# Query normalisation moved into the softmax scale, one key pack fewer, and the splits of three output packs moved, in a two-layer S5 and MLA trunk

## The diff under test

The shared keys take two weight packs in place of three: the rotary columns and their swapped copy share one pack, ScalarE copies the halves of the bank crosswise (`swap_halves`, two instructions of 64 partitions), and VectorE's two multiplications with the rotary tables become four of 64 partitions. The query's factor is no longer multiplied into the queries. VectorE adds the two latent squares and a small share of the input's squares; after the values, TensorE sums them with four matmuls of one column, which puts the sums of 128 tokens on 128 partitions; the factor is then a 128 x 4 column set that goes into the softmax as scale and into the negated maximum. The rotary queries are made ahead of the other query parts, ScalarE instead of VectorE reads the latter, and the first score of a head waits for its own inputs only. The splits of output packs 0 to 2 come behind the heads 0 to 2 of the softmax.

```diff
-FFN1A = KVD + 3
+FFN1A = KVD + 2
@@ ScalarE, shared keys
-                if k == 2:
-                    split(KVD, 2)
+            swap_halves(BK[6], BK[5]).then_inc(s_kx, 1)
             split(FFN1A, 0)
@@ ScalarE, queries
-            root(N_DQ)
             for h in range(HEADS):
                 wait_product(act, MK + h)
                 nc.scalar.activation(KN[:, h, :], BK[(MK + h) % 8][:], ACT.Copy).then_inc(s_ev_a, 1)
+            nc.scalar.preload_act_table(ACT.Sqrt)
             split(UKV, 1)
             split(UQ, 0)
-            root(N_CQ, UT)
-            split(UQ, 1)
-            split(UQ, 2)
-            split(UQ, 3)
+            act.wait_ge(s_rcp, N_DQ + 1)
+            nc.scalar.activation(STAT[:, 20:24], STAT[:, 16:20], ACT.Sqrt, scale=QK_SCALE**2).then_inc(s_rstd, 1)
+            nc.scalar.preload_act_table(ACT.Exp)
+            for h in range(HEADS):
+                wait_product(act, MN + h)
+                nc.scalar.activation(QN[:, h, :], BK[(MN + h) % 8][:], ACT.Copy).then_inc(s_ev_a, 1)
...
-                                     scale=QK_SCALE, accum_out=STAT[:, 8 + t:9 + t]).then_inc(s_exp, 1)
+                                     scale=STAT[:, 20 + t:21 + t], accum_out=STAT[:, 8 + t:9 + t]).then_inc(s_exp, 1)
...
+                if h < AHEAD:
+                    split(WO, h - AHEAD)
@@ VectorE, shared keys
-            tt(KR[:], KR[:], COS[:], ALU.mult)
-            link(tt(UT[:], UT[:], SIN[:], ALU.mult))
+            tt(KR[straight, :], KR[straight, :], COS[straight, :], ALU.mult)
+            tt(UT[swapped, :], UT[swapped, :], COS[swapped, :], ALU.mult)
+            tt(KR[swapped, :], KR[swapped, :], SIN[swapped, :], ALU.mult)
+            link(tt(UT[straight, :], UT[straight, :], SIN[straight, :], ALU.mult))
@@ VectorE, queries
-            dve.wait_ge(s_ssq, N_DQ + 1)
-            ts(RSTD[:], BK[MSTAT % 8][:], 1.0 / D, EPS, ALU.mult, ALU.add).then_inc(s_ev_v, 1)
-            dve.wait_ge(s_ev_v, 1)
-            nc.vector.reciprocal(RSTD[:], RSTD[:]).then_inc(s_rcp, 1)
-            dve.wait_ge(s_ssq, N_CQ + 1)
-            ts(UT[:], BK[MCQ % 8][:], 1.0 / 256, None, ALU.mult).then_inc(s_ev_v, 1)
+            dve.wait_ge(s_sum, ADDED[N_DQ])
+            dve.wait_ge(s_cqsq, 1)
+            link(stt(ACC[:], ACC[:], EPS * 256 / D, SQ[:, 0, :], ALU.mult, ALU.add))
+            dve.wait_ge(s_cqsq, 2)
+            tt(SQ[:, 1, :], ACC[:], SQ[:, 1, :], ALU.add).then_inc(s_sq1, 1)
+            split(UKV, 1)
             for m in range(8):
+                if m == 4:
+                    split(UQ, 0)
                 wait_product(dve, MV + m)
                 nc.vector.tensor_copy(VV[:, m // 2, (m % 2) * 512:(m % 2 + 1) * 512], BK[(MV + m) % 8][:]).then_inc(s_ev_v, 1)
-            split(UKV, 1)
-            dve.wait_ge(s_rstd, N_DQ + 1)
-            link(tt(UT[:], UT[:], RSTD[:], ALU.mult))
-            link(tt(UT[:], UT[:], RSTD[:], ALU.mult))
-            link(ts(UT[:], UT[:], EPS, None, ALU.add))
-            nc.vector.reciprocal(UT[:], UT[:]).then_inc(s_rcp, 1)
-            split(UQ, 0)
-            dve.wait_ge(s_rstd, N_CQ + 1)
-            link(tt(UT[:], UT[:], RSTD[:], ALU.mult))
-            tt(COS[:], COS[:], UT[:], ALU.mult)
-            tt(SIN[:], SIN[:], UT[:], ALU.mult)
-            for h in range(HEADS):
-                if h == 4:
-                    split(UQ, 1)
-                wait_product(dve, MN + h)
-                tt(QN[:, h, :], BK[(MN + h) % 8][:], UT[:], ALU.mult).then_inc(s_ev_v, 1)
+            dve.wait_ge(s_ssq, N_DQ + 1)
+            ts(STAT[:, 16:20], BK[MSTAT % 8][:, 0:4], 1.0 / 256, EPS * EPS, ALU.mult, ALU.add).then_inc(s_ev_v, 1)
+            dve.wait_ge(s_ev_v, 9)
+            nc.vector.reciprocal(STAT[:, 16:20], STAT[:, 16:20]).then_inc(s_rcp, 1)
             for q in range(4):
                 ... rotary queries, unchanged
-            split(UQ, 2)
-            split(UQ, 3)
+            dve.wait_ge(s_rstd, N_DQ + 1)
+            ts(STAT[:, 24:28], STAT[:, 20:24], -1.0, None, ALU.mult).then_inc(s_ev_v, 1)
...
-                ts(STAT[:, 4 + t:5 + t], STAT[:, t:t + 1], -QK_SCALE, None, ALU.mult).then_inc(s_max, 1)
+                tt(STAT[:, 4 + t:5 + t], STAT[:, t:t + 1], STAT[:, 24 + t:25 + t], ALU.mult).then_inc(s_max, 1)
...
+                if h < AHEAD:
+                    split(WO, h - AHEAD)
@@ TensorE
-            for q in range(3):
+            for q in range(2):
                 pack(KVD + q)
...
-            pe.wait_ge(s_sum, ADDED[N_DQ])
-            mm(BK[MSTAT][:], ONES[:], ACC[:], start=True, stop=True).then_inc(s_ssq, 1)
...
-            pe.wait_ge(s_cqsum, 1)
-            free(MCQ)
-            mm(BK[MCQ % 8][:], ONES[:], ACC[:], start=True, stop=True).then_inc(s_ssq, 1)
...
+            pe.wait_ge(s_sq1, 1)
+            sums = free(MSTAT)
+            for t in range(4):
+                last = mm(sums[:, t:t + 1], SQ[:, 1, t * P:(t + 1) * P], ONES[:, 0:1], start=(t == 0), stop=True,
+                          skip_group_check=True)
+            last.then_inc(s_ssq, 1)
...
+            for q in range(4):
+                for side in range(2):
+                    product(MR + 2 * q + side, UQ + side, [2 * q, 2 * q + 1], cq)
             for h in range(HEADS):
                 if h % 4 == 0:
-                    pack(UQ + h // 4)
-                product(MN + h, UQ + h // 4, [2 * (h % 4), 2 * (h % 4) + 1], cq)
-            pack(UQ + 3)
-            for q in range(4):
-                for side in range(2):
-                    product(MR + 2 * q + side, UQ + 2 + side, [2 * q, 2 * q + 1], cq)
-            wait_read(pe, MCQ - 1)
-            wait_read(pe, MID - 1)
-            pe.wait_ge(s_qr, HEADS)
+                    pack(UQ + 2 + h // 4)
+                product(MN + h, UQ + 2 + h // 4, [2 * (h % 4), 2 * (h % 4) + 1], cq)
...
             def scores(h, t):
-                if h >= 1:
+                if h == 0:
+                    wait_read(pe, max(m for m in range(MID) if m % 8 <= t or m == MN))
+                    pe.wait_ge(s_qr, 1)
+                else:
                     pe.wait_ge(s_exp, 4 * (h - 1) + t + 1)
+                    pe.wait_ge(s_qr, h + 1)
```

More of the change, by code:

```diff
@@ L90 @@
              (FFN0A2, IN, 6): 5, (FFN0A2, IN, 8): 6, (FFN0A2, IN, 10): 7}
-N_IN0A, N_S5, N_IN0B, N_KV, N_LAT, N_DQ, N_CQ, N_IN1B, N_FINAL = range(9)
+N_IN0A, N_S5, N_IN0B, N_KV, N_LAT, N_DQ, N_IN1B, N_FINAL = range(8)
 SUMS = {N_S5: (0, 0), N_IN0B: (8, 5), N_KV: (16, 12), N_DQ: (24, 19), N_IN1B: (32, 26), N_FINAL: (40, 33)}
@@ L267, in build @@
     s_qr, s_kro, s_rows = sem("q_turned"), sem("k_rope_copied"), sem("mask_rows_loaded")
-    s_cs_hi, s_cs_lo, s_cq_hi, s_cq_lo, s_cqsq, s_cqsum = (sem(n) for n in (
-        "latent_hi", "latent_lo", "cq_hi", "cq_lo", "cq_squared", "cq_squares_added"))
+    s_kx, s_sq1 = sem("k_rope_swapped"), sem("squares_weighted")
+    s_cs_hi, s_cs_lo, s_cq_hi, s_cq_lo, s_cqsq = (sem(n) for n in (
+        "latent_hi", "latent_lo", "cq_hi", "cq_lo", "cq_squared"))
     s_scores, s_max, s_exp, s_p, s_tp, s_pt, s_o, s_o_hi, s_o_lo = (sem(n) for n in (
@@ L322, in op_slot @@
         return SLOT[k % N_SLOTS][:]
[L324 to L328, removed]
+    MQ, MK, MV, MSTAT, MR, MN, MID = 0, 2, 10, 18, 19, 27, 35
+    ENDS = {MQ: DQ + 1, MQ + 1: DQ + 2, MK + 7: UKV + 1, MV + 7: UKV + 2, MR + 6: UQ + 1, MR + 7: UQ + 2,
+            MN + 3: UQ + 3, MN + 7: UQ + 4}
+    INNER = [m for m in range(MID) if m not in ENDS and m != MSTAT]
     def signal(ins, m):
@@ L340, in wait_read @@
     def wait_read(eng, m):
-        if m < MSTAT:
+        if m < MK:
             eng.wait_ge(s_cq_lo, m + 1)
             eng.wait_ge(s_cqsq, m + 1)
-        elif MK <= m < MCQ:
+        elif m < MV:
             eng.wait_ge(s_ev_a, m - MK + 1)
+        elif m >= MN:
+            eng.wait_ge(s_ev_a, HEADS + m - MN + 1)
         else:
-            eng.wait_ge(s_ev_v, [MSTAT, *range(MCQ, MID)].index(m) + 1)
+            eng.wait_ge(s_ev_v, m - MV + 1)
     def wait_kv_read(eng, k):
@@ L355, in wait_kv_read @@
         else:
-            eng.wait_ge(s_used, KVD + 3)
+            eng.wait_ge(s_used, KVD + 2)
     CONSTS = 3
@@ L710, in _ @@
                 pool.dma_start(KRP[par][side, :], mask[1]).then_inc(s_rows, 16)
-            pool.wait_ge(s_cqsq, 2)
-            pool.wait_ge(s_ssq, N_DQ + 1)
-            nc.gpsimd.tensor_tensor(ACC[:], SQ[:, 0, :], SQ[:, 1, :], ALU.add).then_inc(s_cqsum, 1)
             sum_squares(N_IN1B)
@@ L1418, in _ @@
             dve.wait_ge(s_rope, 1)
+            dve.wait_ge(s_kx, 1)
             tt(KR[:], BK[5][:], RSTD[:], ALU.mult)
@@ L1422, in _ @@
             dve.wait_ge(s_cn, 1)
-            tt(KR[:], KR[:], COS[:], ALU.mult)
-            link(tt(UT[:], UT[:], SIN[:], ALU.mult))
+            straight, swapped = slice(0, 64), slice(64, P)
+            tt(KR[straight, :], KR[straight, :], COS[straight, :], ALU.mult)
+            tt(UT[swapped, :], UT[swapped, :], COS[swapped, :], ALU.mult)
```

(39 more changed lines are left out.)

## The program it belongs to

```python
def rms_norm(x, g):
    return x * lax.rsqrt(jnp.mean(x * x, axis=-1, keepdims=True) + EPS) * g      # EPS = 1e-6

def shared_kv(h, cos, sin, kv_in_norm, w_dkv, kv_latent_norm, w_ukv):            # after layer 0
    kv_a = rms_norm(h, kv_in_norm) @ w_dkv               # 1024 -> 128 latent + 64 rotary
    c_kv = rms_norm(kv_a[..., :128], kv_latent_norm)
    k_rope = apply_rope(kv_a[..., 128:], cos, sin)
    kv = (c_kv @ w_ukv).reshape(bsz, seq, 8, 128 + 128)  # k_nope, v of 8 heads
    ...

def mla_attention(h, cos, sin, k, v, w_dq, q_norm, w_uq, w_o):                   # in layer 1
    c_q = rms_norm(h @ w_dq, q_norm)                     # 1024 -> 256
    q = (c_q @ w_uq).reshape(bsz, seq, 8, 128 + 64)
    q = concat([q[..., :128], apply_rope(q[..., 128:], cos, sin)])
    s = einsum('bqhd,bkhd->bhqk', q, k) / sqrt(192)      # block-causal mask, chunks of 64
    return (softmax(s) @ v).reshape(...) @ w_o
```

## Where the time went without the edit

| | |
|---|---|
| time, median of 3 runs | 1831.92 us (1830.62 to 1832.23) |
| profiled execution: time, span | 1830.58 us, 1828.7 us |
| TensorE busy | 98% of the span |
| VectorE, ScalarE, GpSimd busy | 52%, 35%, 17% |
| chain that ended last | TensorE 88%, VectorE 6%, ScalarE 2% |
| splitting one pack: ScalarE, VectorE | 1.06 us, 1.31 us (means) |
| DMA | 114 GB/s mean |

### Profiler output for the unedited kernel

How to read it: one execution, slowest core, us unless ns; L and a number is a source line. 1 busy time by engine, 2 the same in 40 slices (tenths; PEclk the granted TensorE clock), 3 DMA queues, 4 the chain that set the end, 5 groups by cost and what they waited for, 6 DMA issues and landing times.

```text
span 1828.7 us, 21483 instructions
## 1 busy us (share of the span) xinstructions
PE 1793.1 (98%) x8138; PEld 1469.2 (80%) x8138; DVE 946.0 (52%) x1117; ACT 635.0 (35%) x856; POOL 305.4 (17%) x269
## 2 busy tenths in 40 slices
PE   8999999999999999999999999999989999999997
PEld 6878888879888888888888888888766788888886
DVE  7678968647455344433364444333685553444323
ACT  6322232347334233322243333222434442333222
POOL 7884624016014000000000000000100200000000
PEclk9999999999999999999999999999999999999999
DMA  5345544587422322222223222232310233222221
GB/s 202 110 140 159 164 149 147 184 300 266 126 94 93 103 92 97 98 92 103 93 81 112 94 93 102 92 102 94 98 47 1 93 104 102 93 95 100 92 92 47
DMA packets 80833, 207.77 MB, mean 114 GB/s; under 512 B 24032, under 2 KB 34400, under 8 KB 79744
## 3 DMA queue, kind: packets, MB, share of 16 engines
q1 hardware_dynamic: 69520, 190.38, 31.0%
q0 software_dynamic: 2784, 14.29, 2.4%
q10 hardware_dynamic: 8464, 2.20, 0.5%
HBM read 183.77 MB, written 23.07 MB: 113 GB/s over the span
## 4 chain that ended last, share of the span: by engine, by line
PE 88%; DVE 6%; ACT 2%; issue 2%; DMA 1%; ACTq 0%; SPq 0%; DVEq 0%
PE bank L1574 27%; PE bank L1576 27%; PE bank L1575 27%; DVE w_split L1127 1%; PE bank L1876 1%; PE bank L1878 1%; PE bank L1895 1%; ACT w_split L735 1%; PE bank L1747 1%; PE bank L1764 1%; PE bank L1757 1%; PE bank L1644 1%; PE bank L1887 0%; DMA w_raw<-wstream 0%; ACT x_gained L766 0%
## 5 line engine op out<-in xcount | busy, mean ns | idle before, releaser
L1127 DVE TENSOR_TENSOR w_split<-w_raw,w_split 128x1024 fp32r<-128x1024 f32 x299 | 391.7, 1314 | 627.1 <-ACT w_split L735 626.4
L1574 PE MATMUL bank<-h_split,w_split 128*128 128x512 f32 x1512 | 591.7, 391 | 5.4 <-DVE w_split L1127 2.9
L1576 PE MATMUL bank<-h_split,w_split 128*128 128x512 f32 x1512 | 588.4, 389 | 0.0
L1575 PE MATMUL bank<-h_split,w_split 128*128 128x512 f32 x1512 | 588.3, 389 | 0.0
L735 ACT ACTIVATE w_split<-w_raw 128x1024 fp32r<-128x1024 f32 x299 | 315.4, 1059 | 658.9 <-PE bank L1576 644.0
L1574 PEld LDWEIGHTS bank<-h_split,w_split 128*128 128x128 f32 x1512 | 283.8, 188 | 67.3 <-issue 3.3
L1575 PEld LDWEIGHTS bank<-h_split,w_split 128*128 128x128 f32 x1512 | 283.9, 188 | 59.7 <-issue 1.2
L1576 PEld LDWEIGHTS bank<-h_split,w_split 128*128 128x128 f32 x1512 | 283.8, 188 | 59.0
L1574 PE MATMUL bank<-g_split,w_split 128*128 128x512 f32 (+1 forms) x854 | 329.3, 386 | 0.5 <-DVE g_split L1141 0.5
L1576 PE MATMUL bank<-g_split,w_split 128*128 128x512 f32 (+1 forms) x854 | 328.1, 384 | 0.0
L1575 PE MATMUL bank<-g_split,w_split 128*128 128x512 f32 (+1 forms) x854 | 328.0, 384 | 0.0
(11 more groups left out here) (286 smaller groups left out, 1208.3 us busy)
## 6 DMA issues: line engine op xcount, KB each, us to landing
w_raw<-wstream SPq DMA_DIRECT2D x299, 512.0 KB, 3.5
op_slot<-s_ops SPq DMA_DIRECT2D x5, 2048.0 KB, 9.6
s_ops<-ops_out SPq DMA_DIRECT2D x16, 512.0 KB, 3.3
op_slot<-s_ops POOLq DMA_DIRECT2D x3, 2048.0 KB, 13.8
s_ops<-c_pow POOLq DMA_DIRECT2D x8, 512.0 KB, 5.0
s_ops<-k_window SPq DMA_DIRECT2D x64, 64.0 KB, 3.4
x_res<-xT SPq DMA_DIRECT2D x8, 256.0 KB, 6.8
s_u<-x_gained ACTq DMA_DIRECT2D x8, 256.0 KB, 6.8
```

The lines of the kernel that those rows point to most:

```text
L1127: tt(W[:, r, 1, :], RAW[:, r, :], W[:, r, 0, :].bitcast(F32), ALU.subtract).then_inc(s_lo, 1)
L1574: mm(bank, hi, x_hi, start=start, stop=True, skip_group_check=True)
L1575: mm(bank, hi, x_lo, start=False, stop=True, skip_group_check=True)
L1576: return mm(bank, lo, x_hi, start=False, stop=True, skip_group_check=True)
```

## Measured

Faster: a run takes 0.79% less time than it did.

| | before | after |
|---|---|---|
| median | 1831.42 us (4 runs, 1830.62 to 1832.23) | 1816.71 us (4 runs, 1816.01 to 1817.42) |
| ratio | | 0.9921, 95% interval 0.991 to 0.9933 |
| span of the profiled execution | 1828.7 us | 1814.9 us |

The change takes 14.7 us from the median and 13.8 us from the span of the two profiled executions. TensorE's busy share stays at 98%, so where the time went is read from starts along its list. The first landmark is the sum of squares over the key input, right behind the key packs. This is the row of the kernel before, in TensorE's instructions on the sums' tile from 880 to 1000 us (count; ns min/median/max; first and last start).

What follows compares the result with a forecast made beforehand. The prediction took TensorE, busy for 98% of the span, as the bound, counting its instructions and waits. Nine terms, from -5.4 us for the key pack to +1.5 for half pace, summed to -15.2 us: 1816.7 us, range 1812.5 to 1821.5.

Steps and rivals of the forecast that it cites:

- narrow sums: Query stage, after the values: the four one-column matmuls that replace the wide sums would cost about 1.3 us, an estimate.
- key pack dropped, 24 matmuls: Shared keys: TensorE never waits there, so 5.4 us go if VectorE's extra rotary work stays hidden behind the next packs.
- wait for the key copy: Query stage: TensorE's 2.7 us wait behind ScalarE's late key copy goes, since ScalarE copies the keys at once.
- wait for VectorE's rotary additions: Before the first score: the 5.2 us wait goes, as VectorE gives away eight query reads and turns rotary parts earlier.
- half pace in the first head: First head's scores: half pace after the 5.2 us wait, about 3.2 us, goes if TensorE arrives without a wait.
- two wide sums: Query stage: both wide sums go, the second 1.65 us and the first about 0.9, together 2.5 us.
- half pace in the values: Query stage: half pace after the old 2.7 us wait, costing about 1 us, goes.
- new wait ahead of them: Before the narrow sums: VectorE's split precedes the value copies and needs ScalarE's split; an estimated 2 us of standing.
- half pace behind it: After the new wait at the narrow sums: TensorE at half pace, an estimated 1.5 us lost.
- output splits behind the first heads: Attention: moved splits should hide, TensorE waiting 0.8 us in all; if they held up the softmax, some 25 us given back.

## Looking back

### Why the prediction was right

The forecast was 1816.7 us, 15.2 us below the 1831.92 us then measured before, by a sum of nine terms; the median is 1816.71 us, 14.7 us below a median before of 1831.42. The hit to the last digit is luck, since one term was missing. The mechanism was right in the main, and the main cause is this: TensorE, the engine that sets the end, lost 5.4 us of work at the shared keys and, in the query stage, two waits of 2.7 and 5.2 us together with the half pace that had followed them.

Point by point, with sizes from the two profiles before and after. Half pace means that matmuls of 512 columns start 0.43 us apart in place of 0.23, at a lower granted clock. The wide sums are the two sums of squares over 512 columns that made the factor's row; the narrow sums are the four matmuls of one column in their place.

| term | forecast | measured |
|---|---|---|
| key pack dropped, 24 matmuls | -5.4 | -5.4 |
| wait for the key copy | -2.7 | -2.7 |
| wait for VectorE's rotary additions | -5.2 | -5.2 |
| half pace in the first head | -3.2 | -3.0 |
| two wide sums | -2.5 | -2.5 |
| half pace in the values | -1.0 | -0.9 |
| narrow sums | +1.3 | +1.0 |
| new wait ahead of them | +2.0 | +1.6 |
| half pace behind it | +1.5 | +1.6 |
| output splits behind the first heads | 0 | +1.2 |
| sum | -15.2 | -14.3 |

- **The key pack.** It was said that the 24 matmuls go whole, since TensorE never waits there. It held: with the third pack alone put back the kernel took 1822.06 us, 5.35 us more than the changed kernel, and the sum behind the keys started at the old time. The crosswise copies on ScalarE and the half multiplications on VectorE stayed off the path.
- **The wait of 2.7 us.** It was said to go because ScalarE copies the keys at once and no longer behind a root. In the chain of the kernel before, the first key copy stands behind VectorE's reciprocal for that root.

```profile
1304.36 3.36 DVE rstd L1449
...
1308.28 0.59 ACT k_nope L1025
```

  After the change ScalarE begins its key copies at 1299.6 us, and TensorE goes from the keys to the values without a wait. No run put this back alone.
- **The wait of 5.2 us.** It was said to go because VectorE gives the eight query reads away and turns the rotary parts while TensorE makes the rest. The size was right; of the reason, the second half is shown for 2.4 us of it and the first is not. With the rotary parts last again, and the first score waiting for all of them, a wait of 2.4 us came back (1818.68 us, 2.0 us more than the changed kernel). With VectorE in ScalarE's place for the reads on top of that the wait was still 2.4 us: once the factor is a 128 x 4 column set, whose reciprocal takes 0.18 us, the reads cost nothing. What made the other 2.8 us stays open. In the kernel before, VectorE's list held three things between the last value copy and the first rotary product: 7.1 us for the factor as a row of 512 columns (a reciprocal of 3.35 us and six shorter operations), 4.8 us of query reads and 3.3 us of weight splits. Each is longer than 2.8 us, so by an estimate from these lengths any one of them gone would have been enough.
- **The half pace.** It was said that the first head's scores run at full pace if TensorE comes there without a wait. It held: the kernel before with its 5.2 us wait filled by 22 matmuls whose results nobody uses ran the first head in 4.4 us instead of 7.4, with more work for TensorE and the same softmax. The Trainium skill, "TensorE: Matmul & The Clock Gate", Part 1, says that the array's default state is the lower clock and that activity releases it; the granted clock of 0.60 against 1.00 from 1344 to 1352 us in these two profiles agrees.
- **The new wait.** It was said to come from VectorE's split ahead of the value copies, which needs ScalarE's split behind eight key copies. It measured 1.6 us against an estimate of 2.0, with one link that was not named: ScalarE loads a function table for 1.28 us between the key copies and its split. With the value copies ahead of the splits the wait went, in the profile the half pace behind it too, and the kernel took 1814.1 us, 2.6 us less than the changed one. That half pace, 1.6 us in the profile after, did not come in every profile with this wait.
- **The output splits.** It was said that they hide in attention, because TensorE waited there for 0.8 us in all. That is this line of the waits before.

```profile
PE bank L1895 <- ACT probs_t L1050: 0.8, 1, 0.8
```

  This is the step that failed, by 1.2 us. The one wait before lies at the end of attention, and the splits come at its start. There a split of about 1 us on ScalarE and one on VectorE, one after the other, stand ahead of the second head's exponentials and reach TensorE as three small waits for the turned probabilities. With ScalarE's splits between its copies of the query heads and VectorE's in its idle time ahead of attention, the stretch from the first score to the first product with the values shrank from 12.60 to 11.36 us. The faster first head is not to blame: the kernel before with its 5.2 us wait filled also ran that head at full pace, had its splits ahead of attention, and took 11.45 us for the stretch.

The 0.7 us by which the profiled execution after was late before it reached the change, and a few tenths of reading, make up the difference between the sum and the 13.8 us of the two spans. Not tried: the factor as a row together with the new order, and the old order with the first score waiting for its own inputs only. They would tell whether the new order, or the shorter list of inputs, was enough without the rest.

### What to carry to other kernels

On an engine that is busy for 98% of the span, count the instructions that go and the waits, and add to each long wait the slow stretch behind it: here 5.2 us of standing cost 8.2. A normalising factor that is the same for a whole row of scores was cheaper here as one number per partition, taken by an instruction that runs anyway: the wide form held VectorE for 7.1 us ahead of its reads of the query heads, and its two wide sums cost TensorE 2.5 us. Put movable work into an engine's longest idle stretch, not where it looks free by a mean share: here splits of about 1 us each behind the first head cost TensorE 1.2 us, and in the idle time ahead of attention nothing.

### What the runs showed of the hardware

**Half pace follows a short wait in some profiles and not in others.** After waits of 1.6 to 1.7 us at the same place, ahead of the narrow sums, three profiles of five showed a granted clock of 0.57 to 0.59 over 4 us and the two others 1.00. Four of these five kernels have the same instructions up to there, and one of these four stayed at 1.00. After a wait of 2.4 us ahead of the first score two profiles of two stayed at full pace; after 2.7 us ahead of the wide sum two of two slowed (0.65 and 0.68 from 1310 to 1314 us); after 5.2 us the one profile did (0.60). The half pace began not at the end of the wait but, in the changed kernel, 2.2 us later (1310.1 against 1308.0 us). The Trainium skill, "TensorE: Matmul & The Clock Gate", Part 1, calls the number of slow matmuls at a kernel's start run-variable. These five profiles show a like spread behind a wait. A term for half pace behind a short wait is therefore an average.

**A scale from a column makes the exponential longer.** The 512-column exponentials on ScalarE, as means by form from 1344 to 1410 us of the kernel before (line, shapes, count; busy us, mean ns; idle before), took 688 ns.

```profile
L1041 ACT ACTIVATE probs_even<-bank,attn_stat 128x512 f32<-128x512 f32 x4 | 2.8, 688 | 1.5 <-DVE attn_stat L1491 1.5
```

After the change, with the scale read from a column and no longer a constant, they took 782 (1330 to 1396 us).

```profile
L1042 ACT ACTIVATE probs_even<-bank,attn_stat 128x512 f32<-128x512 f32 x4 | 3.1, 782 | 1.1 <-DVE attn_stat L1486 1.1
```

That is 0.09 us for each of 32 exponentials, off TensorE's path from the third head on. The Trainium skill, "ScalarE: Activation LUTs", section "What ACT_TABLE_LOAD costs", gives about 93 ns for each operand read from a column; the trace agrees.
